# Forty products of constants behind each of the first three turns of a normalization

## What was changed

Behind the turns of the first three blocks of the first normalization TensorE makes 40 products of two constant 128x128 tiles, `ident_r` and `ones_r`, into one more bank of the ring `core`. Nothing reads that bank. The two tiles are made by ScalarE at the start. The ring has six banks, so those that follow take other banks than before.

```diff
@@ -1046,6 +1046,16 @@
                 m = self.nc.tensor.transpose(bank[:, P * j:P * j + P], rows[:, P * (4 * half + j):P * (4 * half + j + 1)],
                                              k.C("ident"))
             m.then_inc(k.sem["turned"], 1)
+        if stage == 0 and i < TT - 1:
+            self.keep_busy(i)
+
+    def keep_busy(self, i):
+
+        k = self.k
+        self.wait_ge("consts_r", 1)
+        bank = self.take("core", ("busy", i))
+        for _ in range(40):
+            self.nc.tensor.matmul(bank[:, 0:P], k.ident_r[:, :], k.ones_r[:, :], start=True, stop=True)
```

## The computation

```python
def rms_norm(x, g):
    xf = x.astype(jnp.float32)
    y = xf * lax.rsqrt(jnp.mean(xf * xf, axis=-1, keepdims=True) + RMS_EPS)
    return (y * g.astype(jnp.float32)).astype(x.dtype)

...
        h = rms_norm(x, norm_mix_pre[l])
        proj = h @ w_in[l]
```

## Where the time went without the edit

| what | value |
|---|---|
| time, median of 3 runs (lowest to highest) | 1770.65 us (1770.16 to 1774.64) |
| the profiled execution's own time, and its span | 1770.45 us, 1768.7 us |
| mean granted TensorE clock | 0.957 of full speed |
| TensorE busy | 1627.1 us, 92% of the span |
| VectorE, ScalarE, GpSimd busy | 742.2, 637.3, 142.7 us |
| the chain of waits that ended last | TensorE 86%, VectorE 7%, ScalarE 5%, issue 1%, DMA 1% |

### Profiler output for the unedited kernel

One profiled execution on the slowest core, in us unless ns is written; L12 is line 12 of the kernel. 1 busy time (PEld: TensorE's weight loads), 2 busy tenths in 40 slices (PEclk: granted clock), 3 DMA queues, 4 the chain that ended last, 5 costly groups with the idle time before them and its releaser, 6 DMA issues.

```text
span 1768.7 us, 17385 instructions
## 1 busy us (share of the span) xinstructions
PE 1627.1 (92%) x6994; PEld 1243.7 (70%) x6994; DVE 742.2 (42%) x1250; ACT 637.3 (36%) x1168; POOL 142.7 (8%) x75
## 2 busy tenths in 40 slices
PE   4999987878899989799999999698999799999998
PEld 2787766755447878588888887576667687877886
DVE  3244432244444353422423235457763543343343
ACT  6233331244454334422222224524463532222222
POOL 1001111000002020011011010100000000000100
PEclk9998997889999999899999999898999899999999
DMA  4222232100001331222322221331110322223222
GB/s 162 64 72 95 72 119 76 48 24 24 13 1 60 107 108 60 95 95 91 103 86 95 90 84 59 120 95 48 48 32 17 110 82 83 83 90 107 90 67 76
DMA packets 38656, 134.98 MB, mean 76 GB/s; under 512 B 5152, under 2 KB 5536, under 8 KB 38320
## 3 DMA queue, kind: packets, MB, share of 16 engines
q1 hardware_dynamic: 38576, 133.88, 23.1%
HBM read 131.76 MB, written 2.10 MB: 76 GB/s over the span
## 4 chain that ended last, share of the span: by engine, by line
PE 86%; DVE 7%; ACT 5%; issue 1%; DMA 1%; POOL 0%; SPq 0%; DVEq 0%; ACTq 0%
PE bank L1010 16%; PE bank L1011 16%; PE bank L1012 16%; PE bank L1027 8%; PE bank L1029 8%; PE bank L1028 8%; PE bank L1200 2%; PE bank L1181 2%; DVE w_lo L1679 2%; ACT w_hi L1279 1%; PE bank L1251 1%; PE bank L1191 1%; PE bank L1238 1%; PE bank L1269 1%; DVE h_lo L1741 1%
## 5 line engine op out<-in xcount | busy, mean ns | idle before, releaser
L1010 PE MATMUL bank<-h_hi,w_hi 128*128 128x512 f32 (+1 forms) x1080 | 442.8, 410 | 3.2 <-issue 2.4
L1011 PE MATMUL bank<-h_hi,w_lo 128*128 128x512 f32 (+1 forms) x1080 | 436.7, 404 | 0.0
L1012 PE MATMUL bank<-h_lo,w_hi 128*128 128x512 f32 (+1 forms) x1080 | 435.7, 403 | 0.0
L1679 DVE TENSOR_TENSOR w_lo<-w_raw,w_hi 128x1024 fp32r<-128x1024 f32 (+2 forms) x191 | 253.3, 1349 | 317.3 <-ACT w_hi L1279 317.3
L1279 ACT ACTIVATE w_hi<-w_raw 128x1024 fp32r<-128x1024 f32 (+3 forms) x239 | 234.1, 1020 | 306.1 <-PE bank L1029 193.7
L1010 PEld LDWEIGHTS bank<-h_hi,w_hi 128*128 128x128 f32 (+1 forms) x1080 | 208.7, 193 | 61.8 <-issue 9.9
L1012 PEld LDWEIGHTS bank<-h_lo,w_hi 128*128 128x128 f32 (+1 forms) x1080 | 207.6, 192 | 52.9 <-issue 1.4
L1011 PEld LDWEIGHTS bank<-h_hi,w_lo 128*128 128x128 f32 (+1 forms) x1080 | 208.4, 193 | 50.3 <-issue 1.4
L2159 POOL TENSOR_TENSOR w_lo<-w_raw,w_hi 128x1024 fp32r<-128x1024 f32 (+2 forms) x48 | 115.9, 2414 | 1467.7 <-ACT w_hi L1279 1467.7
L1027 PE MATMUL bank<-w_hi,f_hi 128*128 128x512 f32 x432 | 172.1, 398 | 5.3 <-DVE x L1679 5.3
L1029 PE MATMUL bank<-w_lo,f_hi 128*128 128x512 f32 x432 | 171.3, 397 | 0.0
(11 more groups left out here) (225 smaller groups left out, 1667.5 us busy)
## 6 DMA issues: line engine op xcount, KB each, us to landing
w_raw<-in_wstream SPq DMA_DIRECT2D x224, 512.0 KB, 4.1
w_raw<-in_wstream SPq DMA_DIRECT2D x12, 256.0 KB, 2.6
x<-in_x SPq DMA_DIRECT2D x4, 512.0 KB, 7.4
w_k<-in_w_k SPq DMA_DIRECT2D x1, 2048.0 KB, 10.8
w_v<-in_w_v SPq DMA_DIRECT2D x1, 2048.0 KB, 9.6
x<-in_x SPq DMA_DIRECT2D x1, 2048.0 KB, 7.9
out<-acc SPq DMA_DIRECT2D x8, 256.0 KB, 2.0
con<-in_constants SPq DMA_DIRECT2D x1, 777.0 KB, 4.5
```

The lines of the kernel that those rows point to most:

```text
L1010: self.nc.tensor.matmul(o, hi[:, j, cols], in_hi[:, j, :], start=(j == 0), stop=False)
L1011: self.nc.tensor.matmul(o, lo[:, j, cols], in_hi[:, j, :], start=False, stop=False)
L1012: done = self.nc.tensor.matmul(o, hi[:, j, cols], in_lo[:, j, :], start=False, stop=(j == nk - 1))
L1679: return self.nc.vector.tensor_tensor(out, a, b, op)
```

## On the chip

Run time stayed within half a per cent, up by 0.45%.

| | before | after |
|---|---|---|
| time, median (lowest to highest) | 1771.22 us (1770.16 to 1774.64), 5 runs | 1779.6 us (1776.45 to 1783.33), 5 runs |
| ratio, 95% interval | | 1.0045 (1.0027 to 1.0063) |
| the profiled execution's time, and its span | 1770.45 us, 1768.7 us | 1780.03 us, 1778.2 us |
| mean granted TensorE clock | 0.957 | 0.957 |
| TensorE busy | 1627.1 us | 1652.7 us |

The account below looks back on a forecast made before the run. Before 34 us ScalarE's and VectorE's block work bounds; the first filling overruns 2.3 to 4.4 us, three later turns regain some 0.5 each, 2.7 us of fast clock becomes waiting: +1 to +3 us, 1773.2 us, range 1769.8 to 1782.5.

Parts of the forecast that it names:

- likeliest case: First normalization: clock rises four to eight microseconds into the first filling, last turn 1 to 3 us late; 1773.2 us.
- What bounds this stretch: Before 34 us: path runs through ScalarE's and VectorE's block work; TensorE idles 4.05, 4.04 and 6.42 us between turns.
- The price of a small product: In the fillings: 0.217 us each at slow clock, 8.7 us for 40; 0.11 us at full clock, 4.4 for 40.
- The clock: First filling: clock rises four to eight microseconds in, filling ends 2.3 to 4.4 us late; next two fit at full clock.
- The strongest way to slower: Fillings: small products never raise the clock, each takes 8.7 us, last turn starts about 43.0, time 1782 us; chance 0.3.
- The return of a fast clock is lost at w_alpha: First product tile: about 2.7 us returned becomes waiting at the gate product for w_alpha; perhaps 1 or 2 us more.

## Review

### Why the prediction was right in part and wrong in its likeliest case

A turn is the eight products that transpose one block; a filling is the run of products that the change puts behind it; a gap is TensorE's idle time between two turns.

**The main cause of the outcome is that the fillings stand in TensorE's queue in front of the next turn and are longer than the gaps they were put into.** In the profile of the changed kernel each filling of 40 takes 8.78 us, in gaps of 4.05, 4.04 and 6.42 us, and the fourth turn comes 10.15 us later after the first than it did (30.48 us against 20.33). The span grew by 9.5 us and the median by 8.4; in a second set of runs the median grew by 5.9. With 18 products in each gap, 4.08 us at the most, the turns kept their distances and the kernel took 1771.82 us against 1771.06. With 40 products in the first gap alone, the fourth turn was 4.17 us late and the kernel 4.1 us slower. With the banks taken and no product made it took 1770.38 us, so the ring of banks has no measurable part in it.

**What bounds this stretch: right.** The prediction said that the path before 34 us is ScalarE's and VectorE's, with TensorE idle between turns, and that a filling delays the next turn by what it overruns its gap by. The chain of waits of the kernel before shows the first, and the kernels with 18 products a gap and with one filling of 40 bear out the second.

**The price of a small product: right.** 0.217 us at the slow clock was forecast from the turning products, 8.7 us for 40; measured 8.78.

**The clock: wrong, and this is the step that failed.** The likeliest case let the clock rise four to eight microseconds into the first filling, about as it does in the first product tile, so that the last turn would be 1 to 3 us late and the time 1773.2 us. In all three profiles of kernels with 40 of these products behind the first turn, that filling took 8.78 us, all at the slow clock. In one execution of the changed kernel it stayed slow through all three, 32 us of busy TensorE; in another it rose at the second. Counted from the first turn, the last was 10.15 and 4.17 us late. I had carried over a rise that followed products of 512 columns to products of 128 that each load 128 columns of weights first. The runs showed that the form matters: 20 products of 512 columns, as long as 40 small ones at the slow clock, raised the clock inside the first filling (6.17 us, then 4.80 and 4.81) and the kernel took 1771.54 us; so did 80 products of 128 columns with weights only 16 columns wide (6.52 us, then 5.04), with 1772.07 us. Both used constants and neither result was read, so constant data and unread results do not keep the clock down. In these two kernels the rest of the likeliest case can be checked, and it held: with the clock up inside the first filling, the last turn came 1.14 and 1.49 us later after the first, and the times were 0.5 and 1.0 us over the kernel before, at and just below the lower end of the 1 to 3 us forecast. The Trainium skill, in "TensorE: Matmul & The Clock Gate", Part 1: The HAM clock gate, says of a run of 64 back-to-back 128x128 products that "The transition happens around 4µs into sustained matmul activity". The wide and the narrow fillings agree with that roughly: by their lengths the clock rose some 4.5 and 5 us after the first turn began, an estimate. The change's own, slow for 8.78 us three times, do not agree, and the measurement decides.

**The strongest way to slower: nearly the outcome, with too low a chance.** It held that small products never raise the clock, that the last turn starts at 43.0 us, and that the time is 1782 us, with three chances in ten. The first profile had 41.26 and the median was 1779.6 us. "Never" is too strong: the clock did rise in a later filling in one execution of the changed kernel and in the kernel with 18 products. The 43.0 was too late because it added whole durations of turns and fillings, of which each ends with the tail of its last product; successive turns stood 10.16 us apart, not 1.94 + 8.7 = 10.6. The range, 1769.8 to 1782.5, held the time only because it reached up to this second case. The larger share of the chances, 0.68, lay on a time within 0.3%, and 0.28 on slower by more; the ratio was 1.0045 (1.0027 to 1.0063) in the first set of runs and 1.0031 (1.0019 to 1.0043) in the second.

**The return of a fast clock is lost at w_alpha: right as far as it was tested.** The prediction said that products of the first tile at full clock, worth 2.7 us, would only lengthen the wait of the gate product for the late load of `w_alpha`. In the changed kernel there was next to no return: its first tile still took 0.61 to 0.63 us a product until 49.05, and 0.3 us came back. Nor was there one with the wide or the narrow products, because the clock fell again in the fourth turn. Where the clock rose earlier in that tile, the gate product did wait for the load: 1.21 us with no products at all, 1.35 us with 18 a gap, and neither kernel was faster than before. With 18 a gap the clock also fell 2.4 us after that wait, and products that take 0.23 us each at full clock took 0.43 for some 3 us; the prediction had named this as a possible 1 or 2 us more. A kernel with the load issued earlier was not run, so whether the saving would reach the end is open.

**Still open.** How often the clock rises in the second or third of the change's fillings isn't known: two profiles show one of each. The times do not tell it: the five and the six runs of the changed kernel spread over 6.9 and 5.0 us, and the five and the 15 of the kernel before that were run with them over 4.5 and 5.3. Nor is it shown what in these small products keeps the clock low in one execution and lets it rise in another. The second profile of the changed kernel is 7.1 us longer than that of the kernel before, though its last turn came only 4.17 us later after the first; 2.9 us of this arose near 380 us, where the clock stayed at half speed for 13.6 us in one piece (39 products made instead of 51). The profile with the 80 narrow products has the same, so single profiles of this program can differ by some 3 us because the clock is low at other times.

### What to carry to other kernels

Work put on an idle engine to keep it busy stands in that engine's queue, so it must end before the work that the path waits for arrives, at the speed that it has when the clock is still slow; here 18 products fitted and 40 did not. If a fast clock is the aim, the form of the products matters: here 512 columns behind each load of weights, or 128 columns with weights 16 columns wide, raised it inside the first filling, and 128 columns with weights 128 wide did not. Then check the idle stretches between the last of them and the work that should profit: after 2.4 to 2.7 us without products the clock fell in three profiles, and it fell only once the next work had begun, so the work right behind a pause can still look fast. Before that, look at what the accelerated work runs into; here a small load, issued late, took the gain in the two kernels whose clock rose early in the first tile.

### What the runs showed of the hardware that was not expected

- TensorE can be busy without a pause for 32 us, with 128x128 products that each load their own weights, and stay at 1.2 GHz (40 products in 8.78 us, three times over); the same program in another execution left it after about 12 us.
- The granted clock of the profile reads 1.00 from the start of the program while products take twice their time: in the stretch from 36 to 39 us of the kernel before it reads 1.00, and the products start 0.43 us apart (0.23 at full clock). In this program it agrees with the durations only from the first fall that it shows; before that the clock has to be read from the durations.
- In the kernel with 18 products the clock fell in an idle stretch of 3.67 us, about 2.2 us after TensorE's last product. In the same kernel it fell once more while large products ran, 2.4 us after the end of a pause of 1.35 us: the wait at `w_alpha` that the earlier clock had brought about. The products from 49.46 to 52.02 took 0.63 us each, and the kernel, 1.4 us ahead of the old times at the gate product, mostly because its first turn had started 1.2 us earlier, lost that lead. A pause of 1.21 us at the same place, in the kernel with no products, cost no clock.
- The clock can outlast a pause and fall behind it. With 20 wide products the pause was 2.74 us and the clock fell 0.1 us into the turn that followed. In the second execution of the changed kernel the pause was 2.59 us, the turn behind it still ran at full clock (1.06 us), and the clock fell 0.2 us after that turn's end, so that the first product tile was slow (0.61 us a product).
